# Key weights folded between the pieces of the first gate, the third block scaled ahead of the first keys

### Which function is being tuned?

```python
mod = (c @ w_mod + b_mod)[:, None, :]
h = rmsnorm(x, norm1_g) * (1 + sc1) + sh1
z = h @ w_in
q, k, v, g, a, cb, cc, ch, ga, gb = jnp.split(z, ...)
la = log_sigmoid(a @ w_alpha + b_alpha) / 16
S_new, o = gla_recurrence(q, k, v, la, S0)      # S_t = diag(exp(la_t)) S_{t-1} + k_t^T v_t
# then: norm and gate of o, a short causal convolution beside it, both merged,
# a projection back, the SwiGLU channel mixer, the final norm
```

### Which lines change?

The first block's gate no longer runs as a whole ahead of the four folds: gate pieces (G), folds (F, the halo columns last) and the square pieces of the third block (n) are mixed by one string. In step 0 the two pieces that scale the third block (S) stand ahead of the keys (K), and the transposes (T) now stand together ahead of the last square pieces of the next block. In later steps a few letters move.

```diff
         fold_a()
-        run(gates[0])
...
-        for h in range(NH):
-            fold_h(h, wk)
-        halo()
-        take(nas[2], 5)
+        def folds():
+            for h in range(NH):
+                fold_h(h, wk)
+                yield
+            halo()
+            yield
+
+        go("FGFnGFGnFGGGFnnn", G=gates[0], F=folds(), n=itertools.islice(nas[2], 5))
         for s_ in range(0, NBK - 2):
...
-            go("GKGGGGKKKSSGkTTTnkkkTnnn" if s_ == 0 else "KkGSSnkKnGGKGGGKTnkkTTnTn" if s_ < NPB else "kkkSknCSnnCTCTTTnnCC",
+            go("GSKGGSKnGKnGKGTTTTnnn" if s_ == 0 else "KkGSSnkKnGGKGGGKTnkTTTnkn" if s_ < NPB else "SkkkCSknCTTCTTnnnCnC",
```

### What did one profiled run look like?

The page is one execution under the profiler, slowest core; times in us unless marked ns, Lnnn a source line. Parts: engine busy times, 40 slices in busy tenths (PEclk is TensorE's granted clock), DMA queues, the critical chain, the costliest instruction groups (busy, mean ns, idle before and its releaser), DMA issues.

```text
span 1398.1 us, 22494 instructions; the slowest of 8 cores (1392.6 to 1398.1 us)
## 1 busy us (share of the span) xinstructions
PE 1316.2 (94%) x7564; PEld 687.1 (49%) x7564; DVE 683.8 (49%) x1250; ACT 495.6 (35%) x1094; POOL 113.1 (8%) x212
## 2 busy tenths in 40 slices
PE   1589999999899999899999999999999999999997
PEld 1245445444555555454445554555555445555443
DVE  2588676445566567633233337932223552222486
ACT  2577274423455455411212116951111001111233
POOL 2001001010000000111111110020000011000000
PEclk9689999999999999999999999999999999999999
DMA  9837313032222222374443559052231007221222
GB/s 205 191 121 187 56 16 66 11 61 57 38 39 39 35 43 42 65 107 60 69 69 54 76 76 269 19 83 39 31 46 31 0 12 101 33 45 31 61 113 105
DMA packets 60811, 98.01 MB, mean 70 GB/s; under 512 B 22710, under 2 KB 25670, under 8 KB 60700
## 3 DMA queue, kind: packets, MB, share of 16 engines
q0 software_dynamic: 29840, 54.06, 26.2%
q1 hardware_dynamic: 30860, 42.52, 10.0%
HBM read 136.04 MB, written 10.25 MB: 105 GB/s over the span
## 4 chain that ended last, share of the span: by engine, by line
PE 72%; ACT 9%; DVE 8%; issue 6%; DMA 5%; DVEq 0%; ACTq 0%; POOL 0%; POOLq 0%; SPq 0%
PE psum L477 70%; ACT sb_arena L460 5%; DVE sb_arena L463 3%; DMA sb_wring<-wfm 3%; ACT sb_tmpB L460 2%; PE psum L480 2%; DVE sb_arena L471 2%; DVE sb_tmpB L471 1%; DMA sb_wring<-w_in 1%; ACT sb_rstd L460 1%; DVE sb_arena L727 1%; DMA sb_arena<-xm 1%; DVE sb_arena L467 0%; DVE sb_arena L474 0%; DVEq L171 0%
## 5 line engine op out<-in xcount | busy, mean ns | idle before, releaser
L477 PE MATMUL psum<-sb_arena,sb_wring 128*128 128x384 bf16 (+4 forms) x4480 | 836.3, 345 | 16.9 <-DVE sb_arena L474 11.6
L477 PEld LDWEIGHTS psum<-sb_arena,sb_wring 128*128 128x128 bf16 x4480 | 431.3, 98 | 396.6 <-issue 54.3
L477 PE MATMUL psum<-sb_wring,sb_arena 128*128 128x512 bf16 (+2 forms) x1596 | 349.3, 377 | 2.8 <-DMA sb_wring<-w_in 1.8
L460 ACT ACTIVATE sb_tmpB<-psum 128x384 f32<-128x384 f32 (+1 forms) x264 | 139.6, 532 | 593.7 <-PE psum L477 567.2
L463 DVE TENSOR_TENSOR sb_arena<-psum,sb_tmpB 128x384 bf16<-128x384 f32 (+5 forms) x238 | 137.0, 580 | 302.1 <-PE psum L477 282.9
L477 PEld LDWEIGHTS psum<-sb_wring,sb_arena 128*128 128x128 bf16 (+1 forms) x1596 | 155.8, 99 | 181.8 <-issue 5.7
L446 POOL DMA_DIRECT2D sb_wring<-wfm x144 | 77.8, 546 | 852.9 <-PE psum L477 737.4
L463 DVE TENSOR_TENSOR sb_tmpB<-psum,sb_tmpB 128x384 f32<-128x384 f32 (+2 forms) x80 | 47.8, 598 | 166.4 <-PE psum L477 166.2
L460 ACT ACTIVATE sb_arena<-sb_arena 128x1024 bf16<-128x1024 f32 (+3 forms) x64 | 68.2, 1067 | 78.8 <-DVE sb_arena L463 63.1
L460 ACT ACTIVATE sb_arena<-psum 128x256 bf16<-128x256 f32 (+7 forms) x151 | 73.7, 500 | 59.5 <-PE psum L477 35.2
L463 DVE TENSOR_TENSOR sb_arena<-psum,sb_arena 128x512 f32<-128x512 f32 (+2 forms) x106 | 72.7, 686 | 35.8 <-PE psum L477 35.6
(11 more groups left out here) (100 smaller groups left out, 548.5 us busy)
## 6 DMA issues: line engine op xcount, KB each, us to landing
sb_wring<-wfm POOLq DMA_DIRECT2D x144, 256.0 KB, 6.8
sb_arena<-xm SPq DMA_DIRECT2D x29, 512.0 KB, 10.0
sb_arena<-xp SPq DMA_DIRECT2D x16, 512.0 KB, 15.4
ym<-sb_arena SPq DMA_DIRECT2D x16, 512.0 KB, 2.6
sb_wring<-w_ffn_out POOLq DMA_DIRECT2D x22, 256.0 KB, 4.7
sb_wring<-w_in POOLq DMA_DIRECT2D x16, 256.0 KB, 10.1
sb_wring<-w_mod POOLq DMA_DIRECT2D x16, 256.0 KB, 7.0
sb_wring<-w_o POOLq DMA_DIRECT2D x8, 256.0 KB, 9.3
```

What stands on the lines that cost most here:

```text
L460: return P.op("act", lambda e: e.activation(out=out, in_=in_, func=func, **kw), reads=reads, writes=writes)
L477: return P.op("pe", lambda e: e.matmul(out, lhsT=lhsT, rhs=rhs, start=start, stop=stop), reads=reads, writes=writes)
```

### How long did it take before?

| what | us |
|---|---|
| median of 3 runs (fastest 1401.9) | 1403.17 |
| the profiled execution | 1399.6 |
| its span, slowest core | 1398.1 |
| TensorE busy in the span | 1316.2 (94%) |
| VectorE busy in the span | 683.8 (49%) |
| ScalarE busy in the span | 495.6 (35%) |

### What did the forecast say?

The prediction took a VectorE chain to bound the changed stretch: 4.4 + 1.7 us of idle and 1 to 2 us of slow matmuls, about 7.5 us, less 1 us, gives 6.5 us saved and 1396.5 us, range 1391 to 1401.5.

### Did it help?

Change in run time: -0.61%.

The changed kernel took 1392.47 us (median of 4 runs, 1391.56 to 1393.51) against 1402.54 us for the kernel before on the same chip. The ratio is 0.9939, with a 95% interval of 0.9925 to 0.9953; it leaves one disturbed run of before out, which is why it lies a little closer to 1 than the ratio of the two medians. That is about 8.5 us (6.6 to 10.5) less.

What follows compares the result with a forecast made beforehand.

Steps and rivals of the forecast that it cites:

- Neither TensorE nor the DMA sets the pace: From about 50 to 84 us of the span, a chain through VectorE was said to set the pace instead.
- The forecast of 6.5 us for the stage: Around the first gate and step 0: about 7.5 us gained from idle time and slow matmuls, less 1 us.
- 4.4 us of idle time ahead of the first keys: TensorE's 4.41 us idle until the first keys at 62.56 us, counted as gained.
- The idle term: TensorE's idle time counted as gained: 4.4 us before the first keys, 1.7 us before the third block's transposes.
- The slow matmuls: First keys on TensorE, 0.34 us a matmul where later ones take 0.24: some 1 to 2 us gained.
- The 1 us taken off for the squares: Two third-block squares between the gate's exponentials on ScalarE delay the sums 1 to 3 us, partly hidden; 1 us deducted.
- the first square would wait for its load and hold up the gate: Strongest adverse case: load wait until some 58 us delays the gate chain, later steps add waits; time about 1406 us.
- the small shifts in later steps: Reordered letters in later steps, where TensorE is nearly always busy: given no gain.

### Why was the prediction right, and where its sum was not?

**The main cause.** The change reorders a stage of some 34 us in which VectorE sets the pace, and shortens it by 7 us; some 2 us more come from an accidental shift of accumulator banks far behind it. Measured from the first product of `fold_a`, the products that follow all the reordered steps came at 111.25 us before and at 104.31 us after (median of the cores; 104.62 us in a second profile of the change). The mix of folds and gate alone brought 2.8 us of that, the new order of step 0 alone 3.7 us.

**"Neither TensorE nor the DMA sets the pace" was right.** TensorE was 94% busy over the span, but not here. Cutting waits by order alone, with the work of every engine as it was, shortened the stage by 6.9 us, and the end came earlier by as much: with the four accumulator banks of before, on which more below, the changed kernel was still 7.6 us faster (ratio 0.9946, 0.9933 to 0.9960). Nothing later swallowed it: the next step took 13.98 us from gate product to gate product, where before it took 13.60 us, and the steps behind that one lost nothing.

**The forecast of 6.5 us for the stage was right, its terms only in part.** It counted 4.4 us of idle time ahead of the first keys as gained. Those keys did start without a wait, but TensorE then waited 4.07 us behind them, because the second block's gate stands behind the same running sums on VectorE, and the sums ended 3.3 us later than before. Set against each other on the slowest cores, the terms are: idle time from 9.8 to 5.0 us, of which the waits ahead of the transposes give 3.0 us and the keys and gates 1.8 us; the 32 key products from 11.75 to 9.14 us; the transposes from 3.25 to 1.95 us; and the first two gate products from 5.41 to 6.82 us, a loss. The idle term was sized too large ahead of the keys and too small ahead of the transposes: it held one wait of 1.66 us, where three more of 0.45 us followed, one for each piece of the scaling. The forecast read the first of them in the timeline; all of them together are 3.0 us. TensorE before (core 1):

```profile
79.77 0.22 PE L480 MATMUL psum<-sb_identb,sb_arena 128*128 128x128 bf16 x1 [0.45 <-DVE sb_arena L467]
80.43 0.22 PE L480 MATMUL psum<-sb_identb,sb_arena 128*128 128x128 bf16 x1 [0.45 <-DVE sb_arena L467]
81.09 2.59 PE L480 MATMUL psum<-sb_identb,sb_arena 128*128 128x128 bf16 x29 [0.45 <-DVE sb_arena L467]
```

That the terms still add up to nearly what was measured is in part luck: one was 2.6 us too large and another 1.3 us too small.

**The slow matmuls were the other term.** Before, the granted clock was 0.50 from 64 to 72 us and 0.62 in the next 4 us: the lower of the two levels, 1.2 of 2.4 GHz, behind 4.41 us of idle time. There 24 key products took 8.18 us. After, the clock was 0.57 from 68 to 72 us, behind the 4.07 us of idle time, and 1.00 again from 72 us on. Between these two cores the slow matmuls give 2.5 us (2.6 us on the keys and 1.3 us on the transposes, less 1.4 us on the gate products), more than the 1 to 2 us of the forecast. But the two cores had the slow stretches at different products; in the mean of the eight cores it is 1.3 us, 1.6 us and a loss of 1.0 us, about 2 us in all, the upper end of the forecast.

**The 1 us taken off for the squares: the size was near, the reason another, and at the end it was worth nothing.** The forecast feared that the first square would wait for its load and hold up the gate. It did wait, until 55.06 us, but the exponential behind it waited for TensorE until 56.85 us in any case; on seven of the eight cores the load cost nothing here, and on four in a second profile of the change. The running sums did end 3.3 us later on the slowest core, and some 1.5 us of that is the first gate product, which took 3.46 us there and 1.89 us on the core shown before. It was slow on two cores of the kernel before, too, and there the sums ended at 12.8 us behind the first product of `fold_a`, on the other six at 11.25 us; after they ended at 13.8 to 14.7 us. With the squares moved behind the gate they ended 0.7 us earlier (13.75 against 14.49 us, median of the cores), and the second block's keys came 1.6 us earlier (24.73 against 26.37 us), but the next gate product only 0.3 us, because it waits for VectorE anyway, and the time stayed (0.9936 against 0.9939).

**Giving the small shifts in later steps nothing was the step that failed.** The kernel before with the letters of the later steps alone changed was 2.2 us faster (ratio 0.9984, 0.9975 to 0.9993). Nothing of it lies in the steps whose letters move: up to the products behind them the time is the same (111.42 against 111.25 us). It lies some 150 us further on. The state pairs draw an even pair of accumulator banks, and the new letters change how often one is skipped. So four later products lie in banks 0 to 3 instead of 1 to 4, and the score product that follows, always in bank 4, need not wait until VectorE has evicted the fourth. TensorE's timeline there, before (core 1) and after (core 5); the first line of each is the last product that waits for its weights:

```profile
312.50 0.60 PE L477 MATMUL psum<-sb_wring,sb_arena 128*128 128x256 bf16 x4 [1.85 <-DMA sb_wring<-w_in]
314.69 0.39 PE L477 MATMUL psum<-sb_arena 128*64 128x64 bf16 x4 [1.59 <-DVE sb_arena L467]
```

```profile
308.96 1.01 PE L477 MATMUL psum<-sb_wring,sb_arena 128*128 128x256 bf16 x4 [3.58 <-DMA sb_wring<-w_in]
309.90 0.42 PE L477 MATMUL psum<-sb_arena 128*64 128x64 bf16 x4
```

The wait for the eviction (L467) stands on all eight cores before, 1.3 to 1.6 us each; after it is gone on five, and on three the value products that follow wait 0.7 us for an eviction. From the last product to those value products it took 2.98 us before and 1.84 us after (median of the cores), so 1.1 us are left there. The kernel before with nothing changed but these four banks was 2.5 us faster (ratio 0.9982, 0.9973 to 0.9991), and the changed kernel with the old banks had the wait of 1.3 us or more back on all cores. From the products with the column of ones, which follow all the reordered steps, to the end of the span it took 1234.5 to 1235.8 us (median of the cores) in the five profiled kernels with banks 1 to 4 and 1232.1 to 1233.6 us in the five with banks 0 to 3. That the banks cause this part is shown; where the rest of the 2 us beyond the 1.1 us lies is not. The score product writes the columns of the bank that the eviction still reads, so with the old banks it has to wait; another bank avoids that.

**Both together.** 6.6 to 6.9 us of the stage and some 2 us of the banks make the 8.5 us measured. The forecast of 1396.5 us lay 4.0 us above the measured 1392.47 us, and the range held it with 1.5 us to spare. About half of the 4.0 us is the banks. The rest is mostly the starting figure: the forecast took its 6.5 us from 1403.17 us, while the ratio puts the kernel before at 1401.0 us (1392.47 divided by 0.9939). The time lay within the range because the part that was forecast was sized well; the part that was not forecast is about a fifth of the gain.

### What carries over to other kernels?

Where several engines take turns, list for one stage every wait of the engine that the end depends on, all pieces of it, and ask which instruction ahead on the releasing engine could come later; filling VectorE's gaps with work that stood behind brought 7 us here without removing an instruction. A wait that is moved ahead of one product can come back behind it, so follow the same release (here the running sums) to the next instruction that needs it. When buffers are drawn from a counter, any change of order shifts the buffers of all later code: compare waits far behind the change as well, and test the shift by itself before it is put down to chance or to the change.

### What did the runs show of the hardware that was not expected?

Cores of one execution went through the same stage at different speed: before, cores 2, 5 and 6 reached the second block's keys at 32.65 to 32.95 us and the other five at 33.96 to 34.43 us. On core 5 the 24 key products took 7.04 us, on core 1 8.18 us.

The eight gate products that began at 51.39 us after took 3.46 us, 0.43 us each, against 0.24 us for products of as many columns later, although the granted clock of 52 to 56 us reads 1.00. The two records don't agree there, and no run settled which is right; the same product took 1.89 us on core 1 before. It is not the change that slows it: in three more profiled kernels that run the first gate as the kernel before does, it took longer than 1.89 us on five, six and six of the eight cores, in the kernel before on two.

The wait for the last value weights sets cores of one program 4 us apart: after, the last product that waits for them began 149.95 to 153.91 us behind the products with the column of ones. That is more than either part of the change brings; medians over the cores, and a mark on both sides of such a wait, were needed to see the 2 us of the banks.
